# Modulation blocks summed slice by slice on VectorE instead of on TensorE

**Trace summary.** One profiled execution on the slowest core, in us unless ns is written; L12 is line 12 of the kernel. 1 busy time (PEld: TensorE's weight loads), 2 busy tenths in 40 slices (PEclk: granted clock), 3 DMA queues, 4 the chain that ended last, 5 costly groups with the idle time before them and its releaser, 6 DMA issues. The chain is left out here.

```text
span 2934.3 us, 41746 instructions
## 1 busy us (share of the span) xinstructions
PE 2673.0 (91%) x15334; PEld 1898.0 (65%) x15334; DVE 1256.4 (43%) x2065; ACT 896.6 (31%) x1421; POOL 221.8 (8%) x372
## 2 busy tenths in 40 slices
PE   5999997998899999999998878997989899798987
PEld 4778875665678887778786656995667433466322
DVE  4333454444634336433346655565552333464101
ACT  1222234443422223322224443343432200343100
POOL 0100003221110000110100001101000100000000
PEclk9999999998999999999999988998999999899999
DMA  7743244332562325674625217866103699525998
GB/s 263 236 158 111 82 119 129 66 79 80 176 197 84 109 79 158 207 228 130 207 78 173 79 51 256 265 182 210 44 29 122 290 427 426 199 65 237 383 428 349
DMA packets 428835, 527.65 MB, mean 180 GB/s; under 512 B 29766, under 2 KB 382532, under 8 KB 416292
## 3 DMA queue, kind: packets, MB, share of 16 engines
q1 hardware_dynamic: 393188, 399.69, 39.5%
q0 software_dynamic: 35520, 126.24, 13.0%
HBM read 524.83 MB, written 1.05 MB: 179 GB/s over the span
## 5 line engine op out<-in xcount | busy, mean ns | idle before, releaser
L1946 DVE TENSOR_TENSOR wlo<-raw,whi 128x1024 fp32r<-128x1024 f32 x392 | 478.3, 1224 | 442.2 <-ACT whi L1469 417.5
L1469 ACT ACTIVATE whi<-raw 128x1024 fp32r<-128x1024 f32 x392 | 414.0, 1057 | 623.9 <-PE bank L709 560.7
L707 PE MATMUL bank<-xhi,whi 128*128 128x512 f32 (+1 forms) x1568 | 576.0, 367 | 3.0 <-DVE xlo L2474 3.0
L708 PE MATMUL bank<-xlo,whi 128*128 128x512 f32 (+1 forms) x1568 | 564.4, 360 | 0.0
L709 PE MATMUL bank<-xhi,wlo 128*128 128x512 f32 (+1 forms) x1568 | 563.1, 359 | 0.0
L707 PEld LDWEIGHTS bank<-xhi,whi 128*128 128x128 f32 x1568 | 296.8, 189 | 80.6 <-issue 38.0
L709 PEld LDWEIGHTS bank<-xhi,wlo 128*128 128x128 f32 x1568 | 296.9, 189 | 45.2
L708 PEld LDWEIGHTS bank<-xlo,whi 128*128 128x128 f32 x1568 | 297.0, 189 | 42.5 <-issue 0.7
L1345 PE MATMUL bank<-experts,gathered 128*64 128x512 f32 (+1 forms) x1024 | 237.6, 619 | 28.8 <-DMA experts<-in_w_up 25.8
L707 PE MATMUL bank<-hhi,whi 128*128 128x512 f32 (+1 forms) x704 | 255.5, 363 | 0.2 <-DVE hlo L2059 0.2
L709 PE MATMUL bank<-hhi,wlo 128*128 128x512 f32 (+1 forms) x704 | 255.2, 362 | 0.0
(11 more groups left out here) (319 smaller groups left out, 3257.9 us busy)
## 6 DMA issues: line engine op xcount, KB each, us to landing
raw<-in_ffn_w_in SPq DMA_DIRECT2D x176, 512.0 KB, 3.9
mod_ring<-in_w_mod POOLq DMA_DIRECT2D x128, 512.0 KB, 4.9
experts<-in_w_gate SPq DMA_DIRECT2D x32, 2048.0 KB, 21.2
experts<-in_w_up SPq DMA_DIRECT2D x32, 2048.0 KB, 20.2
experts<-in_w_down SPq DMA_DIRECT2D x32, 2048.0 KB, 20.8
mod_ring<-in_w_ada POOLq DMA_DIRECT2D x96, 512.0 KB, 5.4
raw<-in_ffn_w_out SPq DMA_DIRECT2D x64, 384.0 KB, 3.2
raw<-in_ffn_w_out SPq DMA_DIRECT2D x64, 320.0 KB, 3.1
```

The source lines that it names most:

```text
L707: pe.matmul(o, wh, hi[:, k0 + k, cols], start=(first and k == 0), stop=False)
L708: pe.matmul(o, wh, lo[:, k0 + k, cols], start=False, stop=False)
L1469: act.activation(whi[:, slot, :], raw[:, slot, :], ACT.Copy).then_inc(*n.mark("hi_ready"))
L1946: dve.tensor_tensor(wlo[:, slot, :], raw[:, slot, :], whi[:, slot, :].bitcast(F32), ALU.subtract)\
```

**Starting point.**

- median of 3 runs: 2947.32 us (2944.76 to 2950.0)
- span of the profiled execution: 2934.3 us
- TensorE matmuls (PE): 2673.0 us busy, 91%
- TensorE weight loads (PEld): 1898.0 us, 65%
- VectorE (DVE): 1256.4 us, 43%
- ScalarE (ACT): 896.6 us, 31%
- GpSimd (POOL): 221.8 us, 8%

**Reference program.**

```python
m_lat = jnp.split((silu_c @ w_mod[i] + b_mod[i])[:, None, :], N_MOD, axis=-1)    # w_mod[i]: 1024 x 9*1024
m_ctx = jnp.split((silu_cc @ w_mod[i] + b_mod[i])[None, None, :], N_MOD, axis=-1)

def swiglu(u, w_in, w_out):
    a, v = jnp.split(u @ w_in, 2, axis=-1)                                       # w_in: 1024 x 2*2816
    return (jax.nn.silu(a) * v) @ w_out

def ffn_sublayer(h, shift, scale, gate, w_in, w_out, g, b):
    y = swiglu(modulate(h, shift, scale), w_in, w_out)
    return layer_norm(ALPHA * h + FFN_RES * gate * y, g, b)

# the second kind of layer: the same with six blocks
m = (jax.nn.silu(cond) @ w_ada + b_ada)[:, None, :]                              # w_ada: 1024 x 6*1024
```

**Patch.** The rider list is laid out anew: an entry now says how many conditions its block serves and over how many steps (`reps`) it spreads. Fourteen of the sixteen riders are multiplied on VectorE: for each slice and condition, the slice times a per-partition scalar is added to a 128x1024 accumulator. After the last slice TensorE sums each accumulator over the partitions with a 128x32 matrix of one column of ones, in four column tiles. Two blocks stay on TensorE as before, and ride in the last feed-forward sublayer.

```diff
-RIDERS = ((("w_mod", 0, 2, 4),), (("w_mod", 1, 1, 2),), (("w_ada_2", 0, 0, 6), ("w_mod", 1, 7, 1)), (("w_ada_2", 1, 1, 3),))
+RIDERS = (((("w_mod", 0, 2, 2, 2, 2),), (("w_mod", 0, 4, 2, 2, 2),)),
+          ((("w_mod", 1, 1, 2, 2, 2), ("w_mod", 1, 7, 1, 1, 1)), (("w_ada_2", 1, 1, 1, 2, 2), ("w_ada_2", 1, 2, 2, 1, 1))),
+          ((("w_ada_2", 0, 0, 2, 2, 2),), (("w_ada_2", 0, 3, 2, 2, 2),)),
+          ((("w_ada_2", 0, 2, 1, 0, 1), ("w_ada_2", 0, 5, 1, 0, 1)), ()))
+SLICES = {1: (3, 3, 2, 0), 2: (1, 2, 1, 2, 1, 1, 0, 0)}
+MACS_AHEAD = 8
...
+    acc = at("acc", [P, 2, MOD_COLS], F32, big + 52 * KB)
...
+            def sum_row(conds_n):
+
+                pe.wait_ge(*n.next("macs_done", conds_n * KD))
+                acquire(6)
+                for g in range(conds_n):
+                    four = acc[:, g, :].rearrange("p (j q c) -> p q j c", j=2, q=4)
+                    for q in range(4):
+                        mm = pe.matmul(bank[6][32 * q:32 * q + 32, 0:MOD_COLS // 4], tab("pick", 1 - g, 33 - g), four[:, q],
+                                       start=(g == 0), stop=(g == conds_n - 1), skip_group_check=True)
+                        if g == conds_n - 1:
+                            mm.then_inc(s["row_summed"], 1)
...
-                        for q in range(4):
-                            if m:
+                        for u in range(4 * reps):
+                            q = u % 4
+                            if m and not on_dve:
                                 mod_pair(q, rider[0])
+                            if on_dve and u == 4 * reps - 1:
+                                for r in range(MOD_RING):
+                                    n.next(f"mod_full{r}", 16 * KD // MOD_RING)
+                                sum_row(rider[3])
...
+            def row_slices(rider, first, count):
+
+                name, _, _, conds_n = rider
+                for k in range(first, first + count):
+                    if k == 0:
+                        dve.wait_ge(*n.peek("row_summed"))
+                    dve.wait_ge(*n.next(f"mod_full{k % MOD_RING}", 16))
+                    for g in range(conds_n):
+                        cond = conds[:, int(name == "w_ada_2"), k, g:g + 1]
+                        x, row = mod_ring[:, k % MOD_RING, :], acc[:, g, :]
+                        if k == 0:
+                            dve.tensor_scalar(row, x, cond, None, ALU.mult).then_inc(*n.mark("macs_done"))
+                        else:
+                            dve.wait_ge(*n.peek("macs_done", 1 - conds_n))
+                            dve.scalar_tensor_tensor(row, x, cond, row, ALU.mult, ALU.add).then_inc(*n.mark("macs_done"))
...
-                        for f in range(2):
-                            units(2)
-                            if rides and f:
+                        for step_no in range(2 * reps):
+                            rep, f = step_no // 2, step_no % 2
+                            if on_dve:
+                                for u in (2 * step_no, 2 * step_no + 1):
+                                    split()
+                                    row_slices(rider, sum(SLICES[reps][:u]), SLICES[reps][u])
+                                dve.wait_ge(*n.next("units_done", 2))
+                            else:
+                                units(2)
...
+                            for k in range(KD):
+                                pool.wait_ge(*n.peek("macs_done", conds_n * (k + 1 - MOD_RING)))
+                                pool.dma_start(mod_ring[:, k % MOD_RING, :], rows[k][:, ds(i * MOD_COLS + block * MOD_COLS, MOD_COLS)])\
+                                    .then_inc(s[f"mod_full{k % MOD_RING}"], 16)
```

More of the change, by code:

```diff
@@ L73, in table_layout @@
                         ("sin", S), ("na_mask", GRID_W), ("wa_mask", 2 * T), ("dft_d", 2 * P),
-                        ("dft_n", 4 * S), ("slots", CAP), ("eighth", KD), ("place", 2 * P), ("squares", 32), ("fold", 8)):
+                        ("dft_n", 4 * S), ("slots", CAP), ("eighth", KD), ("place", 2 * P), ("squares", 32), ("fold", 8), ("pick", 40)):
         out[name] = (at, width)
@@ L128, in make_tables @@
     put("place", p[:, None] // KD + P == np.arange(2 * P)[None, :])
+    put("pick", (np.arange(40) == 1)[None, :])
     put("fold", (p % 32 < 2)[:, None] & ((2 * (p // 32) + p % 32)[:, None] == np.arange(8)[None, :]))
@@ L211 @@
     + [f"mod_used{q}" for q in range(4)]
+    + ["macs_done", "row_summed"]
     + ["act", "dve", "pe_passed", "act_passed",
@@ L231, in ffn_loops @@
 def ffn_loops(riders):
-    todo = [(w, l, first + j, j) for w, l, first, blocks in riders for j in range(blocks)]
-    yield "up", 0, 0, 1, None
+    yield "up", 0, 0, 1, 1, None
     for half, (_, nf) in enumerate(HALVES):
[L236 to L246, removed]
+        first, last = 1 - half, nf // 2
+        for name, l, block, times, conds, reps in riders[half]:
+            yield "up", half, first, times, reps, (name, l, block, conds)
+            first += times * reps
+        assert first <= last
+        if first < last:
+            yield "up", half, first, last - first, 1, None
+        yield "down", half, 0, KD // 2, 1, None
 N_LOADS = DEPTH + 4 + 2 + 1 + 1 + 6 + 4
@@ L502, in up_down @@
                 wo = w_out.rearrange("(k p) n -> p k n", p=P)
-                for kind, half, start, reps, rider in ffn_loops(riders):
+                for kind, half, start, times, reps, rider in ffn_loops(riders):
                     f0, nf = HALVES[half]
-                    with n.loop(sp, reps, dict(split_ready=4)) as i:
-                        for q in range(4):
+                    with n.loop(sp, times, dict(split_ready=4 * reps)) as i:
+                        for u in range(4 * reps):
+                            rep, q = u // 4, u % 4
                             if after_three and q == 3:
@@ L511, in up_down @@
                                 f, part = q // 2, q % 2
-                                unit(wi[:, :, ds(i * 256 + ((f0 + 2 * start + f) * P + part * FF), P)], 1024)
+                                unit(wi[:, :, ds(i * (256 * reps) + ((f0 + 2 * (start + rep) + f) * P + part * FF), P)], 1024)
                             else:
@@ L559, in scale_and_tables @@
             def scale_and_tables():
-                at0, w = lay["fold"]
-                sp.dma_start(tables[:, at0:at0 + w], a["tables"][:, at0:at0 + w]).then_inc(s["fold_loaded"], 16)
+                at0 = lay["fold"][0]
+                sp.dma_start(tables[:, at0:], a["tables"][:, at0:]).then_inc(s["fold_loaded"], 16)
                 first_block(1)
@@ L642, in _ @@
         def _(pe):
-            n = Counts(s, {"split_ready:use": RING})
+            n = Counts(s, {"split_ready:use": RING, "macs_done": MACS_AHEAD})
             use_no = [0]
             pe.sem_inc(s["units_done"], RING)
+            pe.sem_inc(s["row_summed"], 4)
             for b in range(8):
@@ L773, in up_down @@
                 before = input_tiles()
-                for kind, half, start, reps, rider in ffn_loops(riders):
+                for kind, half, start, times, reps, rider in ffn_loops(riders):
                     nf = HALVES[half][1]
                     m = rider is not None
+                    on_dve = m and rider[3] > 0
                     if kind == "down" and start == 0:
@@ L781, in up_down @@
                     used = [0, 1, 2, 3] if kind == "up" else [0, 1]
-                    loop = {"split_ready:use": 4, **{f"bank_read{b}:free": 1 for b in used + [6, 7] * m},
-                            **{f"mod_full{r}": 16 * m * KD // MOD_RING for r in range(MOD_RING)}}
-                    with n.loop(pe, reps, loop):
+                    loop = {"split_ready:use": 4 * reps, **{f"bank_read{b}:free": reps for b in used}, **{f"bank_read{b}:free": 1 for b in [6, 7] * m},
+                            **{f"mod_full{r}": 16 * m * KD // MOD_RING for r in range(MOD_RING)}, "macs_done": rider[3] * KD if on_dve else 0}
+                    with n.loop(pe, times, loop):
                         if kind == "up" and half == 0 and start == 0:
@@ L1445, in _ @@
         def _(act):
-            n = Counts(s, {"units_done": RING, **BANKS})
+            n = Counts(s, {"units_done": RING, "row_summed": 4, **BANKS})
             split_no = [0]
@@ L1500, in split_input, with mod_row @@
                     act.activation(xhi[:, k, :], hm[:, k, :], ACT.Copy).then_inc(*n.mark("xhi_ready"))
-            def mod_row():
-                for q in range(4):
-                    act.wait_ge(*n.next(f"mod_used{q}", KD))
+            def mod_row(on_dve):
+                if on_dve:
+                    act.wait_ge(*n.next("row_summed", 4))
+                else:
+                    for q in range(4):
+                        act.wait_ge(*n.next(f"mod_used{q}", KD))
                 act.activation(mrow[:, :], bank[6][:, 0:MOD_COLS // 4], ACT.Copy).then_inc(*n.mark("bank_read6"))
@@ L1535, in up_down @@
```

(81 more changed lines are left out.)

**Outcome.** Faster: a run takes 1.7% less time than it did.

The changed kernel takes 2896.86 us (median of 4 runs, 2892.74 to 2900.81), the kernel before 2947.72 us in the same comparison: a ratio of 0.9832, with a 95% interval of 0.9816 to 0.9848.

What follows compares the result with a forecast made beforehand. TensorE was taken to bound the up steps: 67 us of slice products off it, 15 us of sums added, net gain 52 us, 4 us taken off for waits; 2947 - 52 + 4, about 2899 us, 8 times in 10 between 2880 and 2930.

Steps and rivals of the forecast that it cites:

- The main cause: Up steps of the feed-forward layers: fourteen blocks' slice products leave TensorE, 67 us, all on the path.
- The prices of a block for two conditions: TensorE, up steps: 4.8 us of slice products removed per block, 1.2 us added for its eight sums.
- The added work on VectorE: Ridden steps: sixteen multiply-adds at 1.25 us, 20 us in two steps' 54 us; VectorE near 18.5 of 27 us busy.
- two slices between splits: VectorE's queue: two slices, 5 us, should not reach TensorE, as weights are split three units ahead.
- The rival: VectorE in order: waits hold back splits, 25 ridden steps grow 3 us each, 75 us lost, 2970 us; slower 0.09.
- I take off 4 us for them: Three blocks riding in one step, three slices at a time: may wait for their transfers, 4 us in all.
- the forecast's terms: Three one-step blocks back on TensorE: 0.6 us sums, 0.34 turn, 4 us for all three; 9 us slower, about 2906.

**Why the prediction was right, and where one term was mis-sized.**

The forecast was 2899 us, between 2880 and 2930, and faster; measured were 2896.86 us. The main cause is the one it named. That the time came within about 2 us is partly luck: one term was some 11 us too good, and a gain of 6 us that it did not see and a few microseconds without a known cause made up for it.

**The cause: the slice products left TensorE, which bounds the up steps.** With the blocks moved to their new sublayers but multiplied on TensorE the kernel took 2944.79 us, as before (ratio 0.9997, 0.9985 to 1.0008). With the fourteen blocks' products done on TensorE once more, on data that is always there, beside the work on VectorE, it took 2955.19 us, 58 us more than the changed kernel. Neither the places nor the waits for slices made the gain, but TensorE's time in the products.

**The prices of a block for two conditions held.** The forecast took 4.8 us off TensorE and put 1.2 us back for the sums over its two accumulators, 3.6 us net; a stretch of five steps with two such blocks takes 115.7 us with them on TensorE and 108.2 us with the change, 3.75 us a block, some 41 us for eleven.

**The added work on VectorE is off the path there.** The forecast priced a multiply-add at 1.25 us and expected two slices between splits not to reach TensorE. Measured are 1.28 us, and the 108.2 us do not change when each multiply-add is cut to 8 columns (0.22 us). The rival, VectorE's order holding back every ridden step by 3 us for a time of 2970 us, did not come: with the multiply-adds cut short the whole kernel gained only 10 us (2887.05 us). The Trainium skill, "VectorE: DVE Perf Modes", section "The TRN2 errata", has (N+151)/0.96 ns for an fp32 `tensor_tensor`; an estimate by it for 1024 elements is 1224 ns, and the trace agrees: the splits take 1224 ns.

**The step that failed: "I take off 4 us for them", the three blocks for one condition that ride in one step of four units.** With the 4 us taken off, the forecast had a gain of 8.6 us in these three (three times 4.8 - 0.6, less 4). But TensorE waits 1.9, 3.6 and 4.0 us for the last multiply-adds of these blocks, 9.5 us, and works slowly after each wait: in one of them its granted clock over 7.5 us is 0.77, a part of it at the lower of its two levels, 1.2 GHz, and its products come 0.43 us apart, after an idle time of 3.96 us. Against the usual distance that is 1.4, 1.55 and 1.1 us more, so 13.6 us in all. The last two of the three, which ride in the second half of their sublayer, cost 6.7 us each on VectorE and 5.5 us if they stay on TensorE; the first breaks even (179.7 us for its half of the sublayer, 180.2 us with it on TensorE). Together the three lose some 2.2 us. The reason is the order in VectorE's queue: six slices fit ahead of the hidden layer's product, the last two stand behind it and a split, and only TensorE's one unit of 5.4 us lies between that and the sum. The Trainium skill, "TensorE: Matmul & The Clock Gate", section "Architectural detail: the array is 16× 32×32, not 1× 128×128", calls VectorE's queue a strict FIFO, and the trace agrees: the last two multiply-adds of the third block start as that split ends, with no idle time of VectorE ahead of them, while TensorE waits. In the last two of the three, slices came late besides (1.93 us of waiting in one, 1.92 us in the other): a slice is fetched only when its place in the ring of four is free, and the sixth slice of the third block, whose transfer was issued at 1054.49 us, could be used only at 1060.71. How much of these two waits is the order and how much the late slices no run separates; at the first block, without late slices, TensorE waits 1.9 us. With these three blocks back on TensorE the kernel took 2892.09 us (ratio to before 0.9826, 0.9802 to 0.985), where the forecast's terms give 2906 us; with all multiply-adds cut short, the stretches with the three blocks took 13.8 us less.

**What stood against it.** In the kernel before, TensorE waited 2.23 us at the first ridden step of two sublayers, for VectorE to read the bank of the blocks that fill the norm. In the timeline of TensorE before, the products after the first of these waits are slow too, those after the second are not:

```profile
802.75 0.95 PE L678 MATMUL bank<-tables,hm 128*128 128x8 f32 x8
805.93 1.07 PE L672 MATMUL bank<-mod_ring,conds 128*32 128x256 f32 x16 [2.23 <-DVE mod L1963]
806.93 0.61 PE L707 MATMUL bank<-xhi,whi 128*128 128x512 f32 x1
807.35 0.63 PE L708 MATMUL bank<-xlo,whi 128*128 128x512 f32 x1
...
1204.14 1.07 PE L672 MATMUL bank<-mod_ring,conds 128*32 128x256 f32 x16 [2.23 <-DVE mod L1963]
...
1205.48 0.39 PE L708 MATMUL bank<-xlo,whi 128*128 128x512 f32 x1
1205.71 0.39 PE L709 MATMUL bank<-xhi,wlo 128*128 128x512 f32 x1
```

The changed kernel needs the bank only at a block's sum, steps later, and has no such wait; with the products repeated on TensorE it is back (4.3 us of idle time). That is 4.5 us of waits and some 1.6 us of slow products.

**The sum.** Eleven blocks at 3.75 us, the waits gone with their slow products (6.1 us) and three blocks that lose 2.2 us together make 45 us. In the two profiled executions the four feed-forward sublayers, each from its second step on, take 44.6 us less, as this sum has it. Measured for the whole kernel are 51 us against the four runs of before in that comparison, and 48 us against the median of all 19, 2944.54 us. The last 3 to 6 us have no cause shown; the stretch after the last feed-forward sublayer, which the change doesn't touch, scatters between 923 and 934 us in six traces, and was 7 us longer in the profiled execution of after than in that of before.

**What to carry to other kernels.**

Work that fills breaks in a bounding engine can move to an engine that waits, if its pieces are laid between that engine's own deadlines; price it per piece from the gap it makes in the bounding engine, not from its busy time. Spreading mattered more than the amount here: sixteen multiply-adds on eight slices over two steps made TensorE wait for nothing, eight multiply-adds squeezed into one step cost as much as they saved or more, as the last ones landed behind other work of an in-order queue right ahead of the reader. (No run spreads a block for one condition over two steps.) A wait of 2 to 4 us on TensorE is to be priced with slow products behind it, 1.1 to 1.6 us here, though one of the five such waits before and after the change brought none.

**What the runs showed of the hardware that had not been expected.**

- The products behind three waits of 1.9 to 4.0 us in the changed kernel came 0.43 us apart instead of 0.23 for 2 to 3.5 us, and added 1.1 to 1.55 us each time. In the kernel before, one wait of 2.23 us was followed by such products and another wait of 2.23 us was not.
- The first multiply of a block (`tensor_scalar`, 128x1024, float32 in SBUF) took 0.75 us, the multiply-add of the same size 1.28 us, as the group of the first shows, of all lines of the trace after:

```profile
L2012 DVE TENSOR_SCALAR acc<-mod_ring,conds 128x1024 f32<-128x1024 f32 x25 | 17.8, 749 | 0.0
```

The Trainium skill, "VectorE: DVE Perf Modes", section "The perf-mode tier table", puts fp32 `tensor_scalar` in SBUF at twice the rate of `tensor_tensor`, and the trace agrees in direction: 749 against 1224 ns, a factor of 1.6.
- Multiply-adds that alternate between two accumulators followed each other every 1.2 us (four in 4.87 us); with one accumulator, each waiting for the one before, two took 2.60 us, which is 1.3 us apart.
